# All token rows of the routed experts fetched by indirect DMA, and their gate and up weights loaded in two halves

### Which function is being tuned?

```python
def _routed_experts(xt, idx, wts, w1, w3, w2):     # xt (384, 1024), w1, w3 (64, 1024, 256), w2 (64, 256, 1024)
    ...
    def block(args):
        rows, e = args
        xb = x_pad[rows]
        return (jax.nn.silu(xb @ w1[e]) * (xb @ w3[e])) @ w2[e]

    out = lax.map(block, (row_token.reshape(n_blocks, MOE_BLOCK), block_expert)).reshape(R, D)
    return jax.ops.segment_sum(out * row_gate[:, None], row_token, num_segments=T + 1)[:T]
```

### What does the change do?

All eight k-tiles are now fetched as whole rows (`FROM_ROWS = 0`): the copy in HBM and each fetched row have 4 KB instead of 2 KB, and a round's `gather` matmuls are gone, with transposes in their place. The first round's columns, made ahead, are gathered by matmuls as before. `fetched` shares memory with `whole_rows`. The scatter matmuls of the second step are spread between the four transposed banks. The loads of gate and up weights are split: k-tiles 0 to 3 are asked for when H has used its first four k-tiles, k-tiles 4 to 7 when H is done.

```diff
-FROM_ROWS = D // 2
+FROM_ROWS = 0
...
-        sb("fetched", P, 2, D - FROM_ROWS),
         sb("whole_rows", P, NT, D - FROM_ROWS),
...
+    fetched = whole_rows[:, 0:2, :]
...
+    FOLLOWED_BY = [(6, 7), (7, 9), (9, 11), (11, 12)]
...
+                    if k == KD // 2 - 1:
+                        ins.then_inc(s_halfway, 1)
                 close_bank(ins)
...
                 elif a_:
                     pe.wait_ge(s_sel, q + 2)
-                    for job in GATHERS[0:2]:
-                        gather(job[2], open_bank(job))
-                    scatter(1 - a_, 6, 7)
-                    out = open_bank(GATHERS[2])
                     pe.wait_ge(s_fetched, 32 * q + 32)
-                    turn_rows(2, out)
-                    scatter(1 - a_, 7, 10)
-                    turn_rows(3, open_bank(GATHERS[3]))
+                    for job in GATHERS:
+                        turn_rows(job[2], open_bank(job))
+                        scatter(1 - a_, *FOLLOWED_BY[job[2]])
                     pe.wait_ge(s_gq, q + 2)
                     close_bank(turn(0, open_bank(("S", 0, 0))))
-                if add:
-                    scatter(1 - a_, 10 if a_ else 6, 12)
+                if add and not a_:
+                    scatter(1 - a_, 6, 12)
...
                         if (h, f) == (1, 1) and not last:
-                            pe.wait_ge(s_w13[1 - a_], 64 * q + 64 * (1 + a_))
+                            pe.wait_ge(s_w13[1 - a_], 128 * q + 64 + 128 * a_)
...
+        def half_gate_up(a_, u, e, half):
+            hh = slice(half * KD // 2, (half + 1) * KD // 2)
+            for m, w in enumerate((ew1, ew3)):
+                sp.dma_start(w13[:, a_, u, m, hh, :], of(w, e).rearrange("(p k) n -> p k n", k=KD)[:, hh, :]
+                             ).then_inc(s_w13[a_], 16)
+
...
         def refill(q, a_, at, kind):
             e = [sp.value_load(expert_of[0:1, u, at], min_val=0, max_val=NE - 1) for u in range(2)]
+            sp.wait_ge(s_halfway, 2 * q + (a_ + 1))
+            for u in range(2):
+                half_gate_up(a_, u, e[u], 0)
             sp.wait_ge(s_filled, filled(q, ("H", a_, 0), kind))
             for u in range(2):
-                gate_up(a_, u, e[u])
+                half_gate_up(a_, u, e[u], 1)
             sp.wait_ge(s_filled, filled(q, ("Y", a_, 1), kind))
             for u in range(2):
                 down(a_, u, e[u])
```

More of the change, by code:

```diff
@@ L2703, in experts @@
     gated = spare[:, NT * D:2 * NT * D].rearrange("p (t n) -> p t n", t=NT)
-    token_ids, row_of_place, fetched, whole_rows = (tiles[n] for n in ("token_ids", "row_of_place", "fetched", "whole_rows"))
+    token_ids, row_of_place, whole_rows = (tiles[n] for n in ("token_ids", "row_of_place", "whole_rows"))
+    fetched = whole_rows[:, 0:2, :]
     rows = nc.dram_tensor("token_rows", (T, D - FROM_ROWS), F32, kind="Internal").ap()
@@ L2718, in experts @@
     s_gslot = sem("gates_by_place_ready")
-    s_scat = sem("outputs_added")
+    s_scat, s_halfway = sem("outputs_added"), sem("first_k_tiles_used")
     s_copied = sem("expert_rows_copied")
```

### Where does the old version spend its time?

How to read it: one execution, slowest core, us unless ns; L and a number is a source line. 1 busy time by engine, 2 the same in 40 slices (tenths; PEclk the granted TensorE clock), 3 DMA queues, 4 the chain that set the end, 5 groups by cost and what they waited for, 6 DMA issues and landing times.

```text
span 1428.9 us, 21288 instructions
## 1 busy us (share of the span) xinstructions
PE 1392.2 (97%) x8025; PEld 984.6 (69%) x8025; DVE 556.2 (39%) x1136; ACT 430.5 (30%) x1021; POOL 306.9 (21%) x247
## 2 busy tenths in 40 slices
PE   7999999999999999999999998999999999999996
PEld 2695898889888986888988865445544455444552
DVE  3467342885356576433222383111212112221124
ACT  3232212222644362223320422222232223222223
POOL 0430323324055542554141010000000000000001
PEclk9999999999999999999999999999999999999998
DMA  9540423213202539321135344999999999999991
GB/s 370 183 134 6 136 81 118 89 60 118 92 27 89 163 143 351 112 89 60 37 126 171 133 192 176 417 418 417 404 400 407 401 397 400 403 403 400 400 385 45
DMA packets 107379, 319.70 MB, mean 224 GB/s; under 512 B 9777, under 2 KB 69937, under 8 KB 78769
## 3 DMA queue, kind: packets, MB, share of 16 engines
q1 hardware_dynamic: 98416, 307.25, 56.0%
q0 software_dynamic: 2560, 8.39, 1.8%
q10 hardware_dynamic: 6336, 3.15, 0.8%
HBM read 314.83 MB, written 3.93 MB: 223 GB/s over the span
## 4 chain that ended last, share of the span: by engine, by line
PE 94%; DMA 2%; DVE 2%; ACT 1%; issue 0%; POOL 0%; SPq 0%; POOLq 0%; DVEq 0%
PE banks L629 21%; PE banks L596 19%; PE banks L2892 16%; PE banks L2941 8%; PE banks L2801 7%; PE banks L1036 4%; PE banks L2779 4%; PE banks L1182 1%; PE banks L868 1%; DMA ring<-in_ada_w 1%; PE banks L603 1%; PE banks L680 1%; PE banks L748 1%; PE banks L2787 1%; PE banks L2793 1%; PE banks L1241 1%
## 5 line engine op out<-in xcount | busy, mean ns | idle before, releaser
L2892 PE MATMUL banks<-w,xg 128*64 128x512 f32 (+1 forms) x1312 | 235.1, 597 | 0.0
L2892 PEld LDWEIGHTS banks<-w,xg 128*64 128x64 f32 (+1 forms) x1312 | 73.8, 127 | 154.5 <-issue 135.5
L3233 POOL DMA_INDIRECT fetched<-token_rows,row_of_place x32 | 30.4, 951 | 503.5 <-DVE row_of_place L3194 456.5
L629 PE MATMUL banks<-hT,ring 128*128 128x192 f32 x792 | 137.7, 326 | 0.0
L629 PEld LDWEIGHTS banks<-hT,ring 128*128 128x128 f32 x792 | 129.7, 190 | 2.1 <-DMA ring<-in_w_in 0.5
L2941 PE MATMUL banks<-w,hidT 128*64 128x512 f32 (+1 forms) x656 | 123.9, 600 | 0.3 <-ACT hidT L2985 0.3
L2801 PE MATMUL banks<-y,selT 128*128 128x512 f32 x384 | 110.7, 410 | 0.0
L629 PE MATMUL banks<-x,ring 128*128 128x192 f32 x528 | 96.9, 327 | 0.9 <-ACT late L1358 0.9
L629 PE MATMUL banks<-x,combos 128*128 128x192 f32 x528 | 96.6, 326 | 0.0
L3075 DVE SCALAR_TENSOR_TENSOR hid<-banks,gslot,sil 128x256 f32<-128x256 f32 x33 | 15.9, 483 | 201.8 <-ACT sil L2983 191.9
L2801 PEld LDWEIGHTS banks<-y,selT 128*128 128x128 f32 x384 | 66.1, 189 | 35.3 <-issue 26.2
(11 more groups left out here) (484 smaller groups left out, 2058.3 us busy)
## 6 DMA issues: line engine op xcount, KB each, us to landing
w<-in_exp_w SPq DMA_DIRECT2D x198, 1024.0 KB, 10.5
ring<-in_w_in SPq DMA_DIRECT2D x46, 1024.0 KB, 5.3
ring<-in_ada_w SPq DMA_DIRECT2D x24, 1024.0 KB, 7.3
ring<-in_w_branch SPq DMA_DIRECT2D x8, 1024.0 KB, 6.1
ring<-in_w_out SPq DMA_DIRECT2D x4, 1024.0 KB, 6.1
arena<-in_sh_w SPq DMA_DIRECT2D x3, 1024.0 KB, 8.0
x<-in_x_sample SPq DMA_DIRECT2D x4, 512.0 KB, 8.4
arena<-in_t_last_layer SPq DMA_DIRECT2D x1, 1024.0 KB, 8.2
```

What stands on the lines that cost most here:

```text
L629: last = mm(out, lhsT=w[:, k, :], rhs=tokens[:, k, :], start=start and k == 0, stop=k == KD // 2 - 1, skip_group_check=not start)
L2892: ins = mm(ps[lo:hi, :], lhsT=xg[:, k, a_ * P + lo:a_ * P + hi], rhs=w13[:, a_, u, :, k, :], start=k == 0, stop=k == KD - 1)
L3233: nc.gpsimd.indirect_dma_start(fetched[:, a_, :], None, rows[:, :], bass.IndirectOffsetOnAxis(ap=row_of_place[:, 2 * a_:2 * a_ + 1], axis= ...
```

### What were the times without the change?

| | |
|---|---|
| median time | 1431.32 us |
| the profiled execution's own time | 1430.79 us |
| its span | 1428.9 us |
| busy: PE, weight loads, DVE, ACT, POOL | 97%, 69%, 39%, 30%, 21% |
| DMA packets, bytes | 107379, 319.70 MB |
| hardware queue q1 (weights) | 307.25 MB, 56.0% of 16 engines |
| software queue q0 (fetched rows) | 8.39 MB, 1.8% of 16 engines |

### Faster or slower?

Run time stayed within half a per cent, up by 0.33%.

The changed kernel takes 1435.31 us (median of 20 runs, 1432.61 to 1440.32), the kernel before 1430.43 us beside it: a ratio of 1.0033, interval 1.0025 to 1.0040. It is slower by a third of a per cent. The profiled execution has a span of 1432.3 us.

A forecast was written before the change was run, and what follows sets the result against it. Transfers were to bound each round at about 33.8 us instead of 32.63; 15 rounds add 18 us, about 14 hidden by the end reserve, leaving 4 us more: 1434 us, range 1420 to 1450.

The forecast's parts named there:

- PE's saving: Expert rounds: PE loses 24 gather matmuls (2.81 us) and gains eight transposes, 1.7 us less, so 30.9 us alone.
- The sum for the transfers: Expert rounds: 32.4 us of weights and fetches, plus doubled rows and smaller pieces, make 33.5 to 34.4 us, say 33.8.
- the weights' smaller pieces: Gate and up loads in each round: pieces of 4 KB instead of 8 KB cost a guessed 0.3 us.
- The reserve at the end: Last down weights land some 8 us after 1381 us, needed near 1404 us: about 14 us of the 18 hidden.
- The second path: Second fetch of a round: doubled rows land 1 to 3 us later, so PE waits 0.5 to 2.5 us.
- The earlier request: Gate and up loads in each round: issuing them earlier only fills the small gap left in the transfers.

### Why was the prediction right, and where it was not?

**The cause of the result.** The forecast was 1434 us with transfers as the bound, and the kernel took 1435.31 us against 1430.43 before. The main cause is the 0.52 MB that each round now fetches more. With the fetched rows cut back to 2 KB and all else left as changed, the kernel took 1414.8 us; with no fetches in the rounds, 1411.0 us. The DMA engines had little left before the change: they ran at 402 GB/s. In the changed kernel they move 413, and at that rate the 13.11 MB of a round before would take 31.7 us of the 32.63 that PE needed. The 0.52 MB more take 1.27 us, and the bound is 33.0. Now PE waits for weights in every step, and a round takes 33.05 us. That is only 0.4 us more than before, since PE's own work became 1.45 us shorter in the same round.

**PE's saving.** The forecast was that PE alone would do a round in 30.9 us, 1.7 less, since 24 gather matmuls (2.81 us) go and eight transposes (1.1 us) come. Without fetches in the rounds PE did it in 31.18 us, 1.45 less. The mechanism held, and the swap itself gave the forecast sum: from the end of the turn of the hidden values to the first down matmul the second step took 3.72 us instead of 5.40. The missing quarter of a microsecond lies behind it, where the forecast looked at nothing: the 16 down matmuls took 3.87 us instead of 3.64. PE stands 0.26 us ahead of them, in each round, for VectorE's copy of the last transposed bank.

**The sum for the transfers.** The forecast was 33.5 to 34.4 us a round, "say 33.8" (its terms, 32.4, 0.3 and 1.0 to 1.8, add to 33.7 to 34.5). The terms held: measured as queue time, the rows took 1.0 us more (forecast 1.0 to 1.8) and the weights' smaller pieces 0.3 us more (forecast 0.3), together 33.8 us. The step that was off is that queue time was taken for clock time: 33.05 us was measured, 0.4 us more than before and not 1.2. Packets overlap, so the shares can add to more than 100%, and the sum does not even say who sets the pace: without fetches the share was 102.0% as well, and PE waited for no weights. The same step made the engines seem fuller before the change than they were (32.4 of 32.63 us, where the bytes at 413 GB/s give 31.7). The view by bytes is simpler: 13.63 MB at 413 GB/s.

The price of the smaller pieces was not measured by itself. With pieces of 8 KB the kernel before moved 417 and 419 GB/s in its first rounds:

```profile
900.00:940.00 40.00, 40.00 (x309) 20.94 (x311) 7.88 (x14) 12.47 (x40) 1.89 (x2) 1.00 1.01 417
```

At 418 GB/s the 13.63 MB would take 32.6 us. By this estimate the pieces cost some 0.4 us of the changed round. No run shows it: where whole rows were fetched with whole loads, PE waited for the rows and transfers were not the bound.

**The reserve at the end.** The forecast let the transfers end 18 us later, of which 14 would be hidden, since the last weights used to land long before they were needed. In the traces the last weights are in at about 1392 us before and 1404 us after, 12 us later, and PE starts its last gate and up matmuls at 1402.0 instead of 1398.6 us, 3.4 us later. But that is not a reserve used up at the end. PE's saving had first put the changed kernel ahead: it started the gate and up matmuls at 1005.6 us where the kernel before started them at 1006.9. From there on PE waited for weights, and twelve rounds of 33.04 us instead of 32.64 cost 4.8 us: 4.8 less 1.3 makes 3.5. The forecast had 15 rounds of 1.2 us more, and 14 us of them hidden at the end. Both terms were far too large, and the errors cancelled. That 1434 lies so near 1435.3 is luck; what was foreseen is that transfers take PE's saving back and leave the time about where it was.

**The second path.** The forecast was that whole rows land 1 to 3 us later and make PE wait 0.5 to 2.5 us a round for them. In the changed kernel that did not happen: they land after 8.3 us instead of 8.0, and after the first round PE does not wait for them. It does happen when gate and up are loaded whole: the fetches land after 10.3 us, 2.3 later than before, PE waits some 2.8 us a round, and the kernel takes 1460.6 us, 2.2% slower than before. What the forecast missed is that the second part of the change cancels this. It saw in the split only a price of 0.3 us a round and an earlier request. The earlier request is indeed worth nothing: asking for both halves late gave 1434.2 us with fetches landing after 8.4 us. The cut is worth 25 us, but only beside whole rows: alone it gave 1430.7 us, no change.

**Why the cut helps.** The four cases of landing time, from issue:

| | gate and up in 8 KB pieces | gate and up in 4 KB pieces |
|---|---|---|
| rows of 2 KB | 8.0 us | 6.7 us |
| rows of 4 KB | 10.3 us | 8.3 us |

Down weights have pieces of 8 KB in all four. A fetch of 2 KB rows has 80 packets and one of 4 KB rows 144; 16 of each are tiny, so 64 and 128 carry rows, 4 or 8 per engine, and twice that for the two fetches of a round. The packets show that weights and rows pass in turn: while the 256 row packets of a round ran, some 281 packets of weights went among them with whole loads, and some 290 with loads cut by k-tiles (tiny packets left out), so a row packet lets about one packet of weights go first, whatever its size. With the whole loads these were 2.30 MB and the rows took 8.4 us from first to last; with the cut loads 1.25 MB and 5.65 us. A full engine moves 413 / 16 = 26 GB/s, so 4 KB are 0.16 us, and by this estimate the smaller packets spare 8 x 0.16 = 1.3 us for the short rows and 16 x 0.16 = 2.5 us for the long ones. The landing times fell by 1.3 and 2.0 us, and the stretch of the long rows by 2.7.

The Trainium skill, DMA: Bandwidth & Descriptors, section "Queues, rings and completion order", says that each DMA engine serves its queues in turn, a whole packet at a time. The counts above agree with turns. That page has several descriptors in a packet, and no run here shows how its packets are related to those that the profile counts.

A cut by k-tiles also makes the transfers smaller and more numerous. That this is not what helps is shown by the loads cut between partitions 63 and 64, which are as small and as many and come at the same moment, but in pieces of 8 KB: again 2.30 MB of weights passed among the rows. The time of that kernel (1872 us) does not compare, since its weights moved at half the rate.

### What carries over to other kernels?

When PE is busy throughout, look at how full the transfers are before trading PE's work for bytes: here 1.45 us of PE work a round were bought with 0.52 MB, which are 1.27 us at the full rate, where only 0.9 us a round was free at that rate. Take the limit from bytes and the rate of a stretch in which PE waits for transfers, not from added queue shares. And where a small transfer that is waited for shares the engines with a stream of large ones, the size of the stream's pieces is part of its latency: a change that looks like a detail may be what makes the other half bearable.

### What did the runs show of the hardware?

Loads to 64 partitions at a time ran at 194 to 206 GB/s (gate and up, with the down weights and rows among them), against 413 GB/s for loads of the same 512 KB to 128 partitions, with the engines' busy share near 1.0 in both.

Where PE stood still for the rows (gate and up loaded whole), TensorE's clock gave way too, in two of the rounds. Windows of that kernel: us, length, busy time of PE, PEld, DVE, ACT and POOL, granted clock, DMA share, GB/s.

```profile
1137.00:1141.00 4.00, 4.00 (x22) 1.25 (x18) 0.00 (x0) 0.00 (x0) 0.00 (x0) 1.00 1.03 421
1141.00:1145.00 4.00, 2.23 (x10) 1.44 (x8) 0.48 (x1) 0.77 (x2) 0.00 (x0) 1.00 1.01 398
1145.00:1149.00 4.00, 3.20 (x12) 2.75 (x13) 0.69 (x1) 0.60 (x1) 0.00 (x0) 0.58 1.01 424
```

After a stretch in which PE was busy for 2.23 of 4 us, the granted clock was 0.58 in the next, so most of it ran at 1.2 GHz instead of 2.4. The round with this window (1130.06 to 1165.51 us on the chain) took 35.45 us, and the one before it, with a clock of 0.64 between 1112 and 1116 us, 36.05, where others took about 34.2. So a wait for rows costs now and then more than its own length. The changed kernel, whose waits for weights are at most 2.6 us, kept a granted clock of 1.00 in every window from 905 to 1390 us.
